# Modulation sums placed anew, and the second layer's experts with high and low rows side by side in the stationary operand

### What is the reference?

```python
for l in range(2):
    mod = silu(c) @ ada_w[l] + ada_b[l]        # 1024 x 6144: six vectors of modulation, 12 chunks of 512 columns
    mod_c = silu(c_ctx) @ ada_w[l][:, :n] + ...  # all six in layer 0, only two in layer 1
    p = modulate(rms_norm(x), sh_a, sc_a) @ w_in[l]
    # two attention branches -> o_m, o_d
    y = sigmoid(gate_m) * (o_m @ w_o_mla) + sigmoid(gate_d) * (o_d @ w_o_diff)
    x = x + g_a * (y @ w_out)
    f = modulate(rms_norm(x), sh_f, sc_f)
    out = (silu(f @ sh_w_gate) * (f @ sh_w_up)) @ sh_w_down          # shared expert
    for e in range(16):                         # each token goes to 2 of 16 experts
        he = silu(f @ moe_w_gate[e]) * (f @ moe_w_up[e])             # 1024 -> 512
        out = out + combine[:, e:e + 1] * (he @ moe_w_down[e])       # 512 -> 1024
    x = x + g_f * out                           # layer 1: latent tokens only
```

### What was edited?

Two things. First, the modulation sums get another plan: their chunks are dealt to four phases (prep, merge, out_proj, shared expert) rather than two, with other numbers of multiply-adds a step, the list of chunk loads and their slots follow, and the modulation of the second norm comes after out_proj in both layers. The totals of sums are unchanged. Second, layer 1 has its own form of the experts: the 64 high and the 64 low columns of a job's rows lie side by side in one 128-column stationary operand, so gate and up take two passes (weights high, weights low) with 16 matmuls each; the lower 64 rows of the PSUM bank are copied out by ScalarE and added by VectorE; the hidden rows are transposed and kept in float32, and down is 8 float32 matmuls with the loaded weights themselves.

```diff
-ADA_PREP = [[(l, n) for n in range(4, 8)] for l in range(DEPTH)]
-ADA_MERGE = [[(0, n) for n in range(8, 12)] + [(1, n) for n in range(4)], [(1, n) for n in range(8, 12)]]
-PREP_STEPS = [[1] * 4 + [5] * 4 + [2] * 8 + [6] * 4, [1] * 4 + [2] * 2 + [2] * 4 + [0] * 2 + [4] * 4]
-MERGE_STEPS = [[8] * 16, [3] * 10 + [2] + [0] * 5]
+ADA_PLAN = {("prep", 0): ([(0, n) for n in (4, 5, 6)], [0] * 4 + [5] * 4 + [2] * 8 + [3] * 4),
+            ("prep", 1): ([(1, n) for n in (4, 5)], [0] * 4 + [4] * 2 + [2] * 4 + [0] * 2 + [0] * 4),
+            ("merge", 0): ([(0, n) for n in (7, 8, 9, 10)], [4] * 16),
+            ("merge", 1): ([(1, n) for n in (6, 7, 8, 9)], [2] * 16),
+            ("out", 0): ([(0, 11), (1, 0), (1, 1)], [8] * 6 + [0] * 2),
+            ("out", 1): ([(1, 10), (1, 11)], [6, 6, 4, 0]),
+            ("sh", 0): ([(1, 2), (1, 3)], [0, 12, 10, 10]),
+            ("sh", 1): ([], [0] * 4)}
...
 def layer_chunks(l):
...
+    at = lambda *pairs: [(l, name, s) for name, s in pairs]
+    prep = at(("ckv", 0), ("cq", 1), ("ada4", 2), ("kd", 3), ("ada5", 5), ("qd", 0))
+    more = at(("vd", 1), ("ukv", 3), ("uq", 0), ("om", 2), ("od", 1), ("g0", 3), ("g2", 0))
     if l == 0:
+        return ([(0, f"ada{n}", n) for n in range(4)] + prep + at(("ada6", 2)) + more +
+                at(("ada7", 5), ("ada8", 4), ("ada9", 5), ("g1", 3), ("g3", 0), ("ada10", 4), ("out0", 5), ("ada11", 3), ("back", None)) +
+                [(1, "ada0", 0), (0, "out1", 2), (1, "ada1", 4), (0, "shg", 1), (0, "shu", 3), (1, "ada2", 2), (0, "shd", 4),
+                 (1, "ada3", 0)])
+    return prep + more + at(("ada6", 5), ("ada7", 4), ("ada8", 5), ("g1", 3), ("g3", 0), ("ada9", 4), ("out0", 5), ("ada10", 3),
+                            ("back", None), ("out1", 2), ("ada11", 0), ("shg", 1), ("shu", 3), ("shd", 4))
...
# TensorE, experts_narrow (layer 1)
+                def weights_times(ps, j, high, x, low, pool_low):
...
+                            mm(ps[:, :], XS[j][:, k, :], high[p][:, ws], start=(k == 0), stop=False)
+                            last = mm(ps[:, :], XS[j][:, k, :], wl[:, ws], start=False, stop=(k == KD - 1))
+                        last.then_inc(e("e_piece"), 1)
...
+                def turn(i, more):
+                    i2, i12 = pe.snap(2 * i), pe.snap(12 * i)
+                    for j in range(2):
+                        up(j, i12 + (6 * j + 4), 4 * i + (2 * j + 2))
+                        if more or j == 0:
+                            pe.wait_ge(e("e_hexl"), i2 + (j + 2))
+                            gate(1 - j, i12 + (6 * j + 7), 4 * i + (2 * j + 3))
+
+                        pe.wait_ge(e("e_hid_done"), i2 + (j + 1))
+                        tp(PS[4][:, 0:P], HID[j][:, 0:P], ident)
+                        for b in range(1, KF):
+                            last = tp(PS[4][:, 64 * b:64 * (b + 1)], HID[j][0:64, P * b:P * (b + 1)], ident[0:64, 0:64])
+                        last.then_inc(e("e_ht_done"), 1)
+                        if more:
+                            pe.wait_ge(e(f"he_loaded{j}"), 16 * i + 32)
+                            rows(j)
+
+                        pe.wait_ge(e(f"ew_loaded{3 * j + 2}_"), 16 * i + 16)
+                        pe.wait_ge(e("e_htf"), i2 + (j + 1))
+                        pe.wait_ge(e("e_y"), 4 * i + (2 * j + 2))
+                        for k in range(KF):
+                            for c in range(2):
+                                last = mm(PS[5 + c][0:64, :], HTF[:, 64 * k:64 * (k + 1)],
+                                          ESLOT[3 * j + 2][:, 1024 * k + 512 * c:1024 * k + 512 * (c + 1)], start=(k == 0), stop=(k == KF - 1))
+                        last.then_inc(e("e_down"), 1)
...
# ScalarE, experts_narrow: the copies of a job
+                def rows(j):
+                    fn(XS[j][:, :, 0:64], wide(PS[j]), ACT.Copy).then_inc(e("e_hexh"), 1)
+
+                def gate_low_rows(j):
+                    fn(GXL, PS[2 if j == 0 else 7][64:P, :], ACT.Copy).then_inc(e("e_xlow"), 1)
...
+                        fn(USUM, PS[3][64:P, :], ACT.Copy).then_inc(e("e_xlow"), 1)
...
+                        fn(HTF, PS[4][:, 0:256], ACT.Copy).then_inc(e("e_htf"), 1)
...
# VectorE
+                def gate_sum(j, ready):
+                    dve.wait_ge(e("e_xlow"), ready)
+                    tt(GSUM, PS[2 if j == 0 else 7][0:64, :], GXL, ALU.add).then_inc(e("e_sum"), 1)
...
-                if l == 0:
-                    ada_flush(0, 11)
-                    after(dve, "dve_mod", (0, 11))
-                    modulation(0, 1)
                 out_proj(l)
-                if l:
-                    after(dve, "dve_mod", (1, 11))
-                    modulation(1, 1)
+                after(dve, "dve_mod", ADA_PLAN["out", l][0][-1])
+                modulation(l, 1)
...
-                experts(l)
+                (experts if l == 0 else experts_narrow)(l)
```

More of the change, by code:

```diff
@@ L370, in build @@
         ELOW = [WR[:, 2 * CHUNK:3 * CHUNK], WR[:, 3 * CHUNK:], QR_[:, :], WR[:, 0:CHUNK], WR[:, CHUNK:2 * CHUNK], KR_[:, :]]
+        XS = [OR[:, 2048 + 1024 * i:2048 + 1024 * (i + 1)].rearrange("p (k n) -> p k n", k=KD) for i in range(2)]
+        GHIGH = [HR[:, 1024 * i:1024 * (i + 1)] for i in range(4)]
+        KFREE = KTD[:, :, :].rearrange("p a n -> p (a n)")
+        HTF = KFREE[:, 0:256]
+        GXL, GSUM, USUM = (KFREE[0:64, 512 * i:512 * (i + 1)] for i in range(1, 4))
         HID = [STG[:, 512 * i:512 * (i + 1)] for i in range(2)]
@@ L383, in build @@
         RTF = RT[:, :, :].rearrange("p a n -> p (a n)")
-        ACC = [[x[:, at:at + 512] for at in (first, first + 512)] for x, first in ((STG, 3072), (RTF, 0), (OWN, 3072))]
+        ACC = [[x[:, at:at + 512] for at in (first, first + 512)] for x, first in ((STG, 3072), (RTF, 0), (OWN, 3072), (STG, 1024))]
         AROW = [STG[0:2, 512 * i:512 * i + FIRST_PE] for i in range(4)]
@@ L513, in ada_home @@
             two = mod_streams(l, n) == 2
-            if any((l, n) in chunks for chunks in ADA_MERGE):
-                return 1, s if two else n % 2
-            return (2 * (n % 2), s) if two else (0, n % 2)
+            phase, at = next((phase, at) for (phase, _), (chunks, _) in ADA_PLAN.items() for at, c in enumerate(chunks) if c == (l, n))
+            if not two:
+                return {"prep": 0, "merge": 1, "out": 3}[phase], n % 2
+            return {"prep": (0, 2, 0), "merge": (1, 1, 1, 1), "out": (3, 1, 3), "sh": (1, 1)}[phase][at], s
         def low_weight(l, kind):
@@ L820, in out_proj @@
                         chunk_done(l, f"out{h}", key)
-                        if h == 0 and t == 1:
+                        if i == 1:
                             ada_columns(l, "merge", 15)
+                        if i >= 2:
+                            ada_columns(l, "out", i - 2)
+                        i += 1
+                for step in (i - 2, i - 1):
+                    ada_columns(l, "out", step)
             def router(l):
@@ L977, in experts, with experts_narrow, gate, up @@
                 holder.clear()
+            def experts_narrow(l):
+                e = lambda name: sem(f"{name}{l}")
+                for b in range(8):
+                    after(pe, *book.get(("read", holder[b]), ("none", 0)))
+                pe.wait_ge(e("tab_ready"), 1)
+                before_last = pe.value_load(TAB[0:1, 65:66], min_val=1, max_val=TURNS - 1)
+                def rows(j):
+                    tp(PS[j][:, 0:P], HE[j][:, 0:P], ident)
+                    for k in range(1, KD):
+                        last = tp(PS[j][:, 64 * k:64 * (k + 1)], HE[j][0:64, P * k:P * (k + 1)], ident[0:64, 0:64])
+                    last.then_inc(e("e_in_done"), 1)
+                def weights_times(ps, j, high, x, low, pool_low):
+                    for p in range(4):
+                        if p < 3:
+                            pe.wait_ge(e("e_low"), low + p)
+                        else:
+                            pe.wait_ge(e("e_plow"), pool_low)
+                        wl = ELOW[3 * j + x][:, 1024 * p:1024 * (p + 1)]
+                        for c in range(2):
+                            k = 2 * p + c
+                            ws = slice(512 * c, 512 * (c + 1))
+                            mm(ps[:, :], XS[j][:, k, :], high[p][:, ws], start=(k == 0), stop=False)
+                            last = mm(ps[:, :], XS[j][:, k, :], wl[:, ws], start=False, stop=(k == KD - 1))
+                        last.then_inc(e("e_piece"), 1)
+                def gate(j, low, pool_low):
+                    weights_times(PS[2 if j == 0 else 7], j, GHIGH, 0, low, pool_low)
+                def up(j, low, pool_low):
+                    weights_times(PS[3], j, HIGH, 1, low, pool_low)
+                pe.wait_ge(e("he_loaded0"), 16)
+                rows(0)
+                pe.wait_ge(e("he_loaded1"), 16)
+                rows(1)
+                pe.wait_ge(e("e_hexl"), 1)
+                gate(0, 1, 1)
+                def turn(i, more):
```

(175 more changed lines are left out.)

35 lines of the change are left out of this document (19 added, 16 removed).

### What did one profiled run look like?

One profiled execution on the slowest core, in us unless ns is written; L12 is line 12 of the kernel. 1 busy time (PEld: TensorE's weight loads), 2 busy tenths in 40 slices (PEclk: granted clock), 3 DMA queues, 4 the chain that ended last, 5 costly groups with the idle time before them and its releaser, 6 DMA issues.

```text
span 1795.7 us, 20937 instructions
## 1 busy us (share of the span) xinstructions
PE 1603.6 (89%) x7058; PEld 1180.9 (66%) x7058; DVE 1119.5 (62%) x1771; ACT 805.9 (45%) x1203; POOL 532.0 (30%) x469
## 2 busy tenths in 40 slices
PE   6998889898989898999999569879879989999993
PEld 2776557576654643788888457546777658888873
DVE  5675467665771323988888466437653438888883
ACT  2432245411100202888888453225311128888883
POOL 1764410000010010444444456440000004444442
PEclk9999899799899799999999879989889899999997
DMA  9331310214243063799999373150254187999982
GB/s 391 143 141 59 141 48 1 93 49 187 94 188 140 1 245 134 280 398 410 403 409 405 128 299 141 59 187 1 94 228 187 46 336 288 385 371 386 371 326 82
DMA packets 36629, 371.52 MB, mean 207 GB/s; under 512 B 4304, under 2 KB 4432, under 8 KB 16720
## 3 DMA queue, kind: packets, MB, share of 16 engines
q1 hardware_dynamic: 32672, 356.47, 50.8%
q0 software_dynamic: 3600, 13.11, 2.0%
q10 hardware_dynamic: 288, 1.05, 0.1%
HBM read 349.11 MB, written 21.50 MB: 206 GB/s over the span
## 4 chain that ended last, share of the span: by engine, by line
PE 76%; DVE 10%; DMA 4%; POOL 4%; issue 3%; ACT 2%; SPq 0%; POOLq 0%; DVEq 0%; ACTq 0%
PE PS L936 10%; PE PS L938 10%; PE PS L937 9%; PE PS L818 5%; PE PS L875 5%; PE PS L805 4%; PE PS L640 3%; PE PS L656 3%; PE PS L658 3%; PE PS L657 3%; PE PS L890 2%; PE PS L793 2%; PE PS L795 2%; PE PS L794 2%; PE PS L721 2%
## 5 line engine op out<-in xcount | busy, mean ns | idle before, releaser
L938 PE MATMUL PS<-VS_R,HT_R 128*128 128x512 f32 x768 | 301.6, 393 | 0.0
L1397 ACT ACTIVATE VS_R<-W 128x1024 fp32r<-128x1024 f32 x256 | 265.4, 1064 | 59.1 <-PE PS L938 51.7
L1925 DVE TENSOR_TENSOR W_R<-W,VS_R 128x1024 fp32r<-128x1024 f32 x192 | 241.8, 1300 | 31.0 <-ACT VS_R L1397 29.0
L2141 POOL TENSOR_TENSOR W_R<-W,VS_R 128x1024 fp32r<-128x1024 f32 x64 | 162.5, 2540 | 323.4 <-ACT VS_R L1397 323.4
L936 PE MATMUL PS<-VS_R,OT_R 128*128 128x512 f32 x512 | 203.4, 397 | 0.2 <-DVE W_R L1925 0.2
L937 PE MATMUL PS<-W_R,OT_R 128*128 128x512 f32 x512 | 200.2, 391 | 0.0
L938 PEld LDWEIGHTS PS<-VS_R,HT_R 128*128 128x128 f32 x768 | 145.2, 189 | 31.1
L936 PE MATMUL PS<-VS_R,HT_R 128*128 128x512 f32 x256 | 104.5, 408 | 8.3 <-DVE HT_R L1952 6.7
L936 PEld LDWEIGHTS PS<-VS_R,OT_R 128*128 128x128 f32 x512 | 96.9, 189 | 20.0 <-DVE W_R L1925 0.7
L937 PEld LDWEIGHTS PS<-W_R,OT_R 128*128 128x128 f32 x512 | 96.8, 189 | 19.2
L793 PE MATMUL PS<-X_R,KTD_R 128*128 128x512 f32 (+1 forms) x256 | 93.2, 364 | 12.2 <-issue 12.1
(11 more groups left out here) (270 smaller groups left out, 3461.5 us busy)
## 6 DMA issues: line engine op xcount, KB each, us to landing
W<-in_moe_w_gate SPq DMA_DIRECT2D x32, 2048.0 KB, 8.5
W<-in_moe_w_up SPq DMA_DIRECT2D x32, 2048.0 KB, 13.7
QT<-in_moe_w_down SPq DMA_DIRECT2D x16, 2048.0 KB, 9.7
KTM<-in_moe_w_down SPq DMA_DIRECT2D x16, 2048.0 KB, 8.9
W<-in_ada_w SPq DMA_DIRECT2D x9, 2048.0 KB, 9.1
VS<-in_ada_w SPq DMA_DIRECT2D x8, 2048.0 KB, 7.7
W<-in_w_g SPq DMA_DIRECT2D x8, 2048.0 KB, 10.3
KTM<-in_ada_w SPq DMA_DIRECT2D x6, 2048.0 KB, 8.3
```

Source lines behind the costliest of these rows:

```text
L938: last = mm(ps[:, :], xl[:, xs], wh[:, ws], start=False, stop=final)
L1397: fn(HIGH[p], ESLOT[3 * j + x][:, 1024 * p:1024 * (p + 1)], ACT.Copy).then_inc(e("e_high"), 1)
L1925: tt(ELOW[3 * j + x][:, cols], ESLOT[3 * j + x][:, cols], HIGH[p], ALU.subtract).then_inc(e("e_low"), 1)
L2141: gt(ELOW[3 * j + x][:, 3072:4096], ESLOT[3 * j + x][:, 3072:4096], HIGH[3], ALU.subtract).then_inc(e("e_plow"), 1)
```

### What were the times without the change?

| what | value |
|---|---|
| median of 3 runs | 1792.14 us (1791.19 to 1792.29) |
| the profiled execution's own time | 1797.66 us |
| its span in the profile | 1795.7 us |
| PE busy | 1603.6 us, 89% of the span |
| DVE busy | 1119.5 us, 62% |
| ACT busy | 805.9 us, 45% |
| POOL busy | 532.0 us, 30% |
| DMA moved | 371.52 MB, mean 207 GB/s |

### What did the forecast say?

TensorE was taken to bound layer 1's experts (283 of 288 us busy), with transfers coming into it after the change; 1792 less 21 (experts) less 9 (plan, net) gave 1762 us, range 1748 to 1779 us.

### Did it help?

Run time went down by 2.3%.

The changed kernel took 1750.98 us (median of 4 runs, 1747.64 to 1754.37) against 1792.22 us before; the ratio is 0.9773 (95% interval 0.9757 to 0.9789), 41 us less. The profiled execution took 1747.64 us, with a span of 1745.4 us. It is the fastest of its four, and the profiled execution before (1797.66 us) was slower than any timed one, so the two traces differ by 50 us. What follows goes by parts of the trace, and by the timed runs for totals.

The account below looks back on a forecast made before the run.

Parts of the forecast that it names:

- The term of the plan: Modulation sums: 5 and 8 us back in merge of layer 0, against 3 to 5 us of later cost; net 9 us less.
- VectorE is not the limit in most stages: Modulation sums keep their total and VectorE doesn't limit most stages; the gain was placed in merge of layer 0.
- the load and the sums: Merge of layer 0: of a gate chunk's load (15.65 us) and eight awaited sums (6.34 us), 5 and 8 us back.
- The cost behind: Modulation after out_proj and sums in the shared stage were to cost 3 to 5 us.
- The term of the experts: Layer 1's expert loop: 16.7 us a job for 18.0, 1.3 us times 16 jobs, 21 us less.
- TensorE's need: Layer 1's experts: about 15.7 us of TensorE a job with transposes, perhaps 16.3 with a wait for hidden rows.
- The ceiling of the transfers: Layer 1's expert loads: at most 385 to 410 GB/s, 16.6 to 17.7 us a job, partly hidden by early loads.
- The way to the other side: Layer 1's loop stays at 18 us a job, held slots and sums add 12 us against 8 saved: 1796 us; slower 0.04.

### Why the direction and the range held and the split did not

**Main cause.** The new plan of the modulation sums and of the chunk loads made the kernel faster, not the new expert loop. With the plan alone the kernel took 1755.4 us against 1793.8 us before, 36 to 38 of the 41 us; with the new experts alone it took 1785.5 us, 6 to 8 us less, and put on top of the plan they gave 4.5 us (1755.4 to 1751.0). The forecast was 1762 us (1748 to 1779) by 21 us from the experts and 9 us net from the plan. That the measured 1751 us lies in the range is luck: one term was far too small, the other far too large, and the two errors largely cancelled.

**The term of the plan, forecast at 9 us net, is mis-sized in both of its halves.** It counted 13 us back in one place, the merge of layer 0, and 3 to 5 us of cost later. In the traces the four stages that gave up sums or got their loads earlier are 64.5 us shorter (prep 16.3 and 14.8, merge 24.8 and 8.6), and the stages that took sums on are 27 us longer (the two traces are 50 us apart and the medians 41, so the sizes hold some of the spread between executions).

- Prep was left out of the forecast altogether, on the sentence that VectorE is not the limit in most stages. TensorE waited there for the kv weights (4.5 us in layer 0, 3.6 us in layer 1), whose load went out at 141.22 us and now at 110.51 us in layer 0. With only the order of loads changed, prep was 7.7 and 6.3 us shorter; with some of its sums made small as well, another 3.9 and 5.3 us. That is, in prep sums on VectorE do stand in TensorE's way, and the place is one that the forecast didn't name: TensorE's own column sums, which stand in its order ahead of the next product and wait for the last multiply-adds of their chunk. With small sums these waits for column sums went from 4.4 to 1.4 us in layer 0 and from 5.1 to 1.0 us in layer 1, and those for the rows of the norms did not shrink. The difference in layer 0 is hardly more than the 3.4 us by which an untouched stage moved between the same traces, and the last 4.7 and 3.2 us of the gain were not taken apart.
- In merge of layer 0 a late load, a queue and the clock added up at one block. The load of a gate chunk was issued behind one of the next layer's modulation chunks, which waited for its slot; VectorE, which makes the low part of the gate chunk, stood still with it and then ran 16 sums for which TensorE's column sums waited, and TensorE came back at the lower clock (branch products that take 6.97 us took 9.66). Two blocks took 52.0 us before, 44.1 us with only the order changed, 37.3 us with the whole change, which also halves the sums of a block; no run tells these halved sums from the earlier load. The forecast priced the load and the sums at 13 us, and left out the clock (by an estimate from the mean of 0.95 over 175 us, some 17 us at 1.2 GHz, which cost half of that; the mean is 1.00 after) and TensorE's own column sums, of which four chunks' worth, 1.7 us each, left the stage. In the undisturbed blocks VectorE's sums are free: shrunk to 8 columns they left the distance from one block to the next at 19.6 us.
- Merge of layer 1 has as many sums as before and is 8.6 us shorter; with only the order of loads changed it was 3.2 us shorter. The rest was not taken apart.
- The cost behind was forecast at 3 to 5 us; it is 27. The shared stage of layer 0 alone is 19.5 us longer with 32 sums in it: TensorE waited 12.4 us for VectorE before the gate rows (1.6 us before the change) and fell to the lower clock there (mean 0.91, was 1.00). The chain of waits of the changed kernel shows the sums, then gate rows of 6.00 us; the chain before has 1.14 and 1.98 us there:

```profile
649.53 6.63 DVE RT L1758 x10
656.15 0.80 DVE STG L1890 x4
656.99 6.00 PE PS L615 x8
```

```profile
682.16 1.14 PE PS L605 x2
684.25 1.98 PE PS L605 x4
```

**The term of the experts, 21 us, failed in one step: the steady rate times all 16 jobs.** The rate was right, 16.85 us a job against 16.7 forecast and 18.0 before. TensorE's need was put at about 15.7 us, and the last two jobs, with no loads beside them, were stored 15.3 and 15.7 us after the one before. The ceiling of the transfers was put at 385 to 410 GB/s, and the loop ran at 401. What sets the rate is only in part that ceiling, though: with 1 MB less of 6.8 to load a job the kernel was 13 us faster, but its steady jobs closed up only to 16.3 us at 340 GB/s. In the chain of waits each job goes through one gate load, issued behind a store and 8.5 us on its way (7.3 us with less to load), through ScalarE's copies and to the next store. The larger miss is that the rate pays only once the loop is filled. The stores of the first three jobs and of the last three, in the trace of the changed kernel (start, us):

```profile
1470.06 0.56 SPq L1223 DMA_DIRECT2D sorted_y<-STG  x1
1487.97 0.53 SPq L1223 DMA_DIRECT2D sorted_y<-STG  x1
1507.14 0.53 SPq L1223 DMA_DIRECT2D sorted_y<-STG  x1
...
1692.47 0.52 SPq L1223 DMA_DIRECT2D sorted_y<-STG  x1
1707.77 0.50 SPq L1223 DMA_DIRECT2D sorted_y<-STG  x1
1723.42 0.47 SPq L1223 DMA_DIRECT2D sorted_y<-STG  x1
```

From first to last store it is 253.4 us, 14.4 us less than before; but the first comes 43.7 us into the stage and not 34.3, which takes 9.3 us back. Of these, some 6 us come with the new loop itself: with the new experts alone and loads as early as before the first store came after 40.6 us. The first three products took 18.1 us for 15.6, because the low parts of twelve pieces must be made first, nine of them on VectorE, and there are fewer matmuls to hide them behind; and from their end to the store it was 16.2 us for 11.7, with a wait of 3.8 us for the hidden rows, which go through more steps, and the down product at a mean granted clock of 0.79 for 1.00. The other 3 us come from the plan, which gives the first expert's slots to late chunks; with those slots freed early the first store came after 40.7 us.

**The way to the other side** named just these held slots and sums behind out_proj, at 12 us of waits. They were there, at 3 us and about 27 us, but the plan gave 64 us ahead of them, so it never came near a slower kernel.

On the ceiling, the Trainium skill, page "DMA: Bandwidth & Descriptors", section "Where 436 GB/s comes from", has 435.2 GB/s for the ports of a core. The trace agrees as an upper bound: no slice of 44 us of the changed kernel is above 410 GB/s, and a stretch of 7.2 us between attention and merge reached 435.

### What carries over to other kernels?

A load list that is issued in order is a part of the schedule: one chunk that must wait for its slot holds back the chunk that TensorE needs next, and the price is the wait, the work that the other engine has queued behind it, and the time at the lower clock after it. Background work on a side engine is free where that engine has slack inside each step and dear where TensorE waits for it (a product in TensorE's own order that gathers it, the sums behind a split that waits for a load, the last step ahead of a product), so count it by the stage, when it is taken out and when it is put in. For a loop that is sped up, price filling and draining apart from the steady rate: with 16 jobs, 9 us of start took back most of 14. And look for a round through a queue: a load issued behind a store, whose landing the next store awaits, can set a pace of its own; here the chain shows it, and no run changed it.

### What did the runs show of the hardware that was not expected?

What a stop costs afterwards, at the lower clock, is nearly as large as the stop: in merge of layer 0 the idle time of TensorE fell by 10 us (175.20 - 162.41 against 150.40 - 147.75), and its busy time by another 15 us, of which 7 us are column sums that moved; the other 8 us fit the mean clock of 0.95.

The DMA share of a window doesn't say that transfers are the limit. The old loop had a share of 0.96 at 370 GB/s over 190 us with TensorE busy 189.4 of them; the new one has 1.00 at 401 GB/s and TensorE busy 181.8, and at 340 GB/s, with less to load, the share is still 0.90. The first of these rows:

```profile
1500.00:1690.00 190.00, 189.43 (x885) 155.74 (x884) 159.63 (x147) 161.93 (x191) 83.75 (x33) 1.00 0.96 370
```

The Trainium skill, page "Perfetto Trace Analysis", section "Identifying the Most-Contended Engine", calls the occupancy of the 16 DMA engines misleading and would have the rate taken in its place; the trace agrees, with these three rates.
